# Feed-forward blocks of 8, 8 and 6 channel tiles in place of 6, 8 and 8 in a four-layer decoder trunk

## The chip, the cores and the metric

The kernel runs on one core of a Trainium2 chip. The metric is the device time of one execution in microseconds (us), lower is better. Each time is the median of several executions; the span is that of one execution taken by the hardware profiler.

## The reference, cut to what matters

The program computes one inference step of a four-layer trunk for 512 prompt tokens and 64 sample tokens (576 in all, model width 1024). Layer i has a mixer of its own (gated MLP, convolution, latent attention, gated MLP), then a feed-forward network, and a post-norm behind each:

```
s1, a1, g1, s2, a2, g2 = split(silu(c) @ ada_w[i] + ada_b[i])      # adaLN: 1024 x 6144 weights
x = LN(ALPHA * x + g1 * mixer(x * (1 + a1) + s1))
h = x * (1 + a2) + s2
x = LN(ALPHA * x + g2 * ((silu(h @ wg) * (h @ wu)) @ wd))           # wg, wu: 1024 x 2816, wd: 2816 x 1024
```

Everything is float32.

## The kernel before, in words

**Layout.** Activations lie with channels on the 128 partitions and the 576 tokens along the free axis, in two halves of 288. A channel tile is 128 channels: the model has 8, the feed-forward's inner width 22. A float32 value is split into an upper and a lower part (w_hi, w_lo; h_hi, h_lo; a_hi, a_lo), and a product is three matmuls for each 128 channels of depth: upper by upper, upper by lower, lower by upper.

**Feed-forward.** `GU` (line 56) cuts the 22 inner tiles into three blocks of (first tile, count). For each block `gate_up` makes the gated activations (a_hi, a_lo, one slot for each tile of the block, 8 at most), and then a down-projection multiplies them by that block's rows of wd and adds the 8 output tiles to xa: 8 tiles x 2 halves = 16 products, whose depth is the block's count. Behind blocks 0 and 1 this is `down` (TensorE line 1298, VectorE line 2955), behind block 2 it is `down_norm` (lines 1446 and 2826), which feeds the norm as well, or `down_last` in the last layer (lines 1524 and 2885).

**Tiles.** Tiles 0 to 3 (below `PAIRED_FROM`) are computed directly. Each later tile is "paired": `paired_products` (line 1572) forms the gate and the up result of both token halves from seven products of depth 4 instead of eight. It needs sums and differences of the weights, which VectorE (`form_sums`, `form_last`, `form_low`, lines 3005 to 3032), ScalarE (`ffn_gates`, line 2262) and GpSimd (`forms_early`, `forms_late`, lines 1045 and 1072) make one tile ahead. VectorE's `paired` (line 3048) combines the seven banks; ScalarE and GpSimd write a_hi and a_lo of the tile before (`gated_upper`, line 2253, `gated_lower`, line 1064). Ahead of a tile's first bank VectorE waits for the a_lo of the tile before (line 3055).

**Block ends.** The down-projection begins with `late_products` (line 1279): the first two output tiles, both halves, go over all depth but the block's last tile, and only then over that last tile. GpSimd splits two units of wd ahead of the last tile's a_lo (lines 1106, 1107) and the others behind it.

**Last down-projection and norm.** TensorE's order in `down_norm` is: output tiles 0 to 3, both halves; tiles 4 to 7, half 0; four statistics matmuls; tile 4, half 1, in two parts with the rest of half 0's statistics between them (wait on part_ready, line 1501); tiles 5 to 7, half 1. VectorE adds each product to xa (`add_norm`, line 2730: one instruction for half 0, three for half 1, lines 2739 to 2744) and sums xa and its squares over the channel tiles (`sums`, line 2748, `squares`, line 2752; the squares are ScalarE's). Then come `Stats`, `normalise` and `first_half` (lines 2758 to 2806), the last of which makes h_lo, on which the next layer's first products wait (`first_four`, line 1357).

**Weights.** All weights go through five slots of 1024 words a partition. The class `Plan` (line 544) writes the order of the units beforehand, with the count of finished products that frees each slot. SyncE's one queue issues the loads in that order (`load_to`, line 824), GpSimd splits them (`split_to`, line 993: line 998 the upper part, line 1001 the lower). A unit of wd has 1024 words where the block has 8 tiles, 768 where it has 6.

**adaLN.** The 24 "pairs" of a layer's adaLN product (each 1 MB of weights, eight recorded matmuls) run in the feed-forward of the layer before. `ada_groups(l)` (line 67) says behind which tile how many of them run on TensorE, beside four at the start and the rest in the next layer. Four buffers hold their weights. `ada_asked` (line 86) tells SyncE how far to load them behind each tile's weights: by the groups done two tiles before, so that a buffer's reader has passed.

**Residuals.** ScalarE scales xa for the coming addition (`residuals`, line 2167), 16 pieces, of which the last four run in tiles 4 and 5 of block 0.

Of the kernel before, what the change touches and what calls it, by code (L numbers as in the profile page):

```python
# [52 lines left out]
ADA_FIRST = 4  # L53


GU = ((0, 6), (6, 8), (14, 8))
PAIRED_FROM = 4
QK = KT // 2
HALF_UNIT = UNIT // 2
# [7 lines left out]
def ada_groups(l):  # L67

    if l % 3 == 1:
        return {5: 4, 11: 3, 15: 2}, 3  # L70
    if l % 3 == 2:
        return {5: 4, 9: 4, 13: 4, 17: 4}, 4
    return {5: 4, 9: 4, 13: 4, 17: 3, 20: 3}, 2


def ada_behind(l, m):
# [4 lines left out]
def ada_used_by(l, m):  # L81

    return ADA_FIRST + sum(n for t, n in ada_groups(l)[0].items() if t <= m)


def ada_asked(l, m):
# [6 lines left out]
    last = max(done)  # L93
    apart = any(last < first <= m for first, _ in GU)
    return ada_used_by(l, m - 2) + (ADA1 if apart else min(ADA1, m - last))
# [54 lines left out]
def half_cols(h):  # L150
    return slice(h * HALF, (h + 1) * HALF)


def trunk(nc, A, O):
    ctx = ExitStack()
    with ctx:
# [179 lines left out]
        ms = Place(h_at, HB, "mla-h2")  # L336
# [270 lines left out]
        def plan_down_norm(w, k0, kt, by_half=False):  # L607
            us = [plan.unit(wcols(w, k0, k0 + kt, m * P, P)) for m in range(4)]
            if by_half:
                plan.product(4)  # L610
            for u in us:
                plan.product(1 if by_half else 2, u)
            us = [plan.unit(wcols(w, k0, k0 + kt, m * P, P)) for m in range(4, KT)]
            plan.product(4)
            for u in us:
                plan.product(1, u)
# [72 lines left out]
        def plan_ffn(l):  # L689
            wg, wu, wd = A["ffn_w_gate"][l], A["ffn_w_up"][l], A["ffn_w_down"][l]  # L690
            for n, (first, count) in enumerate(GU):
                for m in range(first, first + count):
# [21 lines left out]
                if n < 2:  # L714
                    plan_down_all(wd, first, count)
                    plan.mark[l, "d", n] = len(plan.srcs)
            plan_down_norm(wd, GU[2][0], GU[2][1])
            plan.mark[l, "end"] = len(plan.srcs)
# [53 lines left out]
        def paired_tiles(n):  # L772

            first, count = GU[n]
            return range(max(first, PAIRED_FROM), first + count)
# [43 lines left out]
        def _(sp):  # L819
# [21 lines left out]
            def ada_to(l, end):  # L841

                while AP.n < ADA_PAIRS * l + min(ada_ring(l) if l else ADA_PAIRS, end):
                    p = AP.n - ADA_PAIRS * l
                    g, k = divmod(p, KT)
                    if l == 0:
                        buf, full, _, free = ada_place(p)
                        sp.wait_ge(ada_used, free)
                    else:
                        buf, full = ada_slot(l, p), ada_full1[p % ADA1]  # L850
                        if p >= ADA1:
                            sp.wait_ge(ada_used, AP.n - ADA1 + 1)
                    sp.dma_start(buf.unsqueeze(1), wcols(A["ada_w"][l], k, k + 1, g * 2048, 2048)).then_inc(full, 16)
                    AP.up()
# [13 lines left out]
            def ffn(l):  # L868

                if l + 1 < DEPTH:  # L870
# [3 lines left out]
                    ada_to(l + 1, 3)  # L874
                    for n, (first, count) in enumerate(GU):
                        for m in range(first + (first == 0), first + count):
# [115 lines left out]
        def _(pool):  # L992
# [89 lines left out]
            def ffn(l):  # L1082

                for n in range(len(GU)):
                    ms = paired_tiles(n)
# [1010 lines left out]
        def _(act):  # L2096
# [70 lines left out]
            def residuals(t, n0=0, n1=2 * KT):  # L2167

                act.wait_ge(h_ready, 4 * (t + 1))
                for n in range(n0, n1):  # L2170
                    h, m = divmod(n, KT)
                    fn(xa[:, m, half_cols(h)], xa[:, m, half_cols(h)], ACT.Identity,
                       scale=ag[:, t, m:m + 1], bias=ab[:, t, m:m + 1]).then_inc(xa_ready, 1)
# [35 lines left out]
            def gate(q, b, func, **kw):  # L2209

                act.wait_ge(acc_free, G.n - 2 + BANKS)
                act.wait_ge(acc_ready, G.n + 1)
                fn(sg[:, q, :], pb[:, b, 0:HALF], func, **kw).then_inc(sg_ready, 1)
                G.up(2)

            def first_gates():

                for q in range(2):
                    gate(q, G.n % BANKS, ACT.Silu)
# [7 lines left out]
            def upper_gate(l, m):  # L2227

                ug, _ = paired_units(l, m)
                form_raw(ug)  # L2230
                fn(w_hi[:, plan.slot[ug], :], w_raw[:, plan.slot[ug], :], ACT.Copy).then_inc(form_hi, 1)

            def upper_up(l, m):

                _, uu = paired_units(l, m)
                form_raw(uu)
                fn(w_hi[:, plan.slot[uu], HALF_UNIT:], w_raw[:, plan.slot[uu], HALF_UNIT:], ACT.Copy
                   ).then_inc(form_hi, 1)

            def upper_sums(l, m, q, free=None):  # L2240

                _, uu = paired_units(l, m)
                act.wait_ge(form_sum, 3 * q + 2)
                if free is not None:
                    act.wait_ge(*free)
                for e in (1, 0):
                    fn(w_hi[:, SLOTS - 1, e * HALF_UNIT:(e + 1) * HALF_UNIT], pb[:, sum_banks[l][e], :], ACT.Copy  # L2247
                       ).then_inc(form_hi, 1)
                act.wait_ge(form_s3, q + 1)
                fn(w_hi[:, plan.slot[uu], 0:HALF_UNIT], w_raw[:, plan.slot[uu], 0:HALF_UNIT], ACT.Copy  # L2250
                   ).then_inc(form_hi, 1)
# [10 lines left out]
            def ffn_gates(n, l):  # L2262

                t, ms = 2 * l + 1, paired_tiles(n)
                free = plan.sums_free[l, n]
                free = free[1] if isinstance(free, tuple) else plan.freed[free]
                first, _ = GU[n]
                if n == 0:
                    first_gates()
                    act.wait_ge(t_sum, 3 * l + 1)  # L2270
                    fn(t1_hi[:], t1_raw[:], ACT.Copy).then_inc(t_hi, 1)
                    residuals(t, 0, 3)
                    act.wait_ge(t_sum, 3 * l + 2)
                    fn(t3_hi[:], t3_raw[:], ACT.Copy).then_inc(t_hi, 1)
                    gate(0, G.n % BANKS, ACT.Silu)
                    residuals(t, 3, 6)
                    gate(1, G.n % BANKS, ACT.Silu)
                    upper_gate(l, ms[0])
                    residuals(t, 6, 9)
                    gate(0, G.n % BANKS, ACT.Silu)  # L2280
                    act.wait_ge(t_sum, 3 * l + 3)
                    act.wait_ge(acc_ready, plan.mark[l, "turned"])
                    fn(h_hi[:, 0:QK, half_cols(1)], hf[:, 1], ACT.Copy).then_inc(t_hi, 1)
                else:
                    upper_gate(l, ms[0])
                upper_up(l, ms[0])
                upper_sums(l, ms[0], FQ.n, free)
                if n == 0:
                    residuals(t, 9, 12)
                    gate(1, G.n % BANKS, ACT.Silu)  # L2290
                for m in ms:
                    act.wait_ge(form_sum, 3 * FQ.n + 3)
                    fn(s4_hi[:], s4_raw[:], ACT.Copy).then_inc(form_hi, 1)
                    if n == 0 and m == ms[0]:
                        act.wait_ge(t4_made, l + 1)
                        act.wait_ge(t_lo_dve, 2 * l + 2)
                        fn(t4_hi[:], t4_raw[:], ACT.Copy).then_inc(t_hi, 1)
                    act.wait_ge(acc_free, BANKS + G.n)
                    act.wait_ge(acc_ready, G.n + 1)
                    fn(sg[:, 0, :], pb[:, G.n % BANKS, 0:HALF], ACT.Copy).then_inc(pair_kept, 1)  # L2300
                    if m != ms[0]:
                        gated_upper(m - 1 - first)
                    if n == 0:
                        residuals(t, 12 + 2 * (m - ms[0]), 13 + 2 * (m - ms[0]))
                    if m != ms[-1]:
                        upper_gate(l, m + 1)
                        upper_up(l, m + 1)
                        upper_sums(l, m + 1, FQ.n + 1)
                    for e in range(2):
                        act.wait_ge(acc_free, BANKS + G.n + 5 + e)  # L2310
                        fn(sg[:, e, :], sg[:, e, :], ACT.Silu).then_inc(sg_ready, 1)
                    if n == 0:
                        residuals(t, 13 + 2 * (m - ms[0]), 14 + 2 * (m - ms[0]))
                    G.up(7)
                    FQ.up()
                gated_upper(ms[-1] - first)
# [1395 lines left out]
```

## Time and profile before

| | |
|---|---|
| time, median of 3 runs | 3018.11 us (3015.66 to 3021.75) |
| profiled execution, its own time | 3020.06 us |
| its span | 3018.3 us |
| TensorE clock granted, mean | 0.991 of full |
| DMA | 354.84 MB, mean 118 GB/s |

Read it so: the profiled execution is 1.95 us above the median, and its span 1.8 us below its own time. A matmul's end is modelled and overlaps the next one's start; the distance from start to start is what it costs. "Idle before" counts from the end of the engine's last instruction. PE is TensorE's matmul, PEld its weight load, DVE VectorE, ACT ScalarE, POOL GpSimd; a q behind an engine's name (DVEq) is its sequencer. Line numbers are those of the kernel.

### The profile page before, as it was taken

What the parts mean: (1) busy time and instruction counts of PE and PEld (TensorE: products, weight loads), DVE (VectorE), ACT (ScalarE), POOL (GpSimd) and SP (SyncE); (2) the same over time, 40 slices, a digit from 0 to 9 for tenths busy, and PEclk for the clock granted to TensorE, in tenths of its full rate; (3) what the DMA queues carried; (4) which work ended last, traced back from release to release, by engine and by line L of the source; (5) the groups of instructions that cost most, each with busy time, mean ns of one, the idle gap of its engine ahead of it and who ended that gap; (6) DMA issues with size and microseconds to landing.
All of it is one profiled execution on the core that took longest, in us unless ns stands there. A gap on an engine that the chain in (4) does not pass through costs nothing.

```text
span 3018.3 us, 53505 instructions
## 1 busy us (share of the span) xinstructions
PE 2910.3 (96%) x21220; PEld 2680.0 (89%) x21220; DVE 1639.8 (54%) x3129; ACT 914.7 (30%) x1789; POOL 1739.0 (58%) x1193
## 2 busy tenths in 40 slices
PE   6999999999999999999989999999999999999997
PEld 4789989999977799999976588999997999899997
DVE  3253674636563774636565547463663536856363
ACT  2220142414220342414233314241432302424141
POOL 2446547758656456858620045685764465478685
PEclk8999999999999999999999999999999999999999
DMA  6633434343344534444321334444422333222332
GB/s 232 243 111 91 125 109 160 94 124 100 98 126 126 183 113 161 147 139 148 96 66 47 94 122 136 148 141 140 140 78 79 97 94 102 65 84 85 85 98 74
DMA packets 450485, 354.84 MB, mean 118 GB/s; under 512 B 26120, under 2 KB 424832, under 8 KB 437933
## 3 DMA queue, kind: packets, MB, share of 16 engines
q1 hardware_dynamic: 435744, 324.79, 34.8%
q10 hardware_dynamic: 14493, 26.63, 3.0%
q8 instruction: 169, 2.77, 0.4%
q14 instruction: 79, 0.65, 0.1%
HBM read 337.86 MB, written 5.25 MB: 114 GB/s over the span
## 4 chain that ended last, share of the span: by engine, by line
PE 46%; issue 23%; POOL 18%; POOLq 8%; DVE 3%; DVEq 1%; ACT 1%; SPq 1%; DMA 0%; ACTq 0%
PE pb L1162 45%; POOL w_lo L1001 15%; POOLq L1000 7%; POOL prod L1027 1%; POOL diag L1010 1%; DVEq L3017 0%; POOL t_raw L1091 0%; POOLq L1095 0%; POOLq L1093 0%; PE pb L1999 0%; DVE pr L3080 0%; POOLq L1053 0%; POOL w_lo L1043 0%; SPq L953 0%; POOL w_hi L998 0%
## 5 line engine op out<-in xcount | busy, mean ns | idle before, releaser
L998 POOL TENSOR_SCALAR w_hi<-w_raw 128x1024 fp32r<-128x1024 f32 (+2 forms) x272 | 298.1, 1096 | 753.9 <-DMA w_raw<-in_gmlp_w_in 281.0
L1001 POOL TENSOR_TENSOR w_lo<-w_raw,w_hi 128x1024 fp32r<-128x1024 f32 (+2 forms) x272 | 647.7, 2381 | 44.7 <-issue 44.7
L1162 PE MATMUL pb<-a_hi,w_hi 128*128 128x288 f32 x2176 | 594.3, 297 | 2.1 <-DVEq L3349 1.9
L1162 PE MATMUL pb<-a_lo,w_hi 128*128 128x288 f32 x2176 | 589.2, 295 | 0.0
L1162 PE MATMUL pb<-h_hi,w_hi 128*128 128x288 f32 x2144 | 562.7, 298 | 16.2 <-DVE pb L2988 5.6
L1162 PE MATMUL pb<-h_lo,w_hi 128*128 128x288 f32 x2144 | 543.6, 295 | 0.0
L1043 POOL TENSOR_TENSOR w_lo<-w_raw,w_hi 128x512 fp32r<-128x512 f32 x288 | 377.6, 1334 | 154.5 <-DVE s_raw L3024 69.0
L1162 PEld LDWEIGHTS pb<-h_hi,w_hi 128*128 128x128 f32 x2144 | 391.8, 188 | 31.1 <-DVEq L2814 8.0
L1162 PEld LDWEIGHTS pb<-a_hi,w_hi 128*128 128x128 f32 x2176 | 408.7, 188 | 9.0 <-POOL a_lo L1068 4.2
L1162 PEld LDWEIGHTS pb<-a_lo,w_hi 128*128 128x128 f32 x2176 | 409.1, 188 | 0.7
L1162 PEld LDWEIGHTS pb<-h_lo,w_hi 128*128 128x128 f32 x2144 | 388.0, 188 | 0.0
L1162 PE MATMUL pb<-h_hi,w_lo 128*128 128x288 f32 x2144 | 357.2, 295 | 5.9 <-POOL w_lo L1001 3.3
L1162 PE MATMUL pb<-a_hi,w_lo 128*128 128x288 f32 x2176 | 352.6, 295 | 0.4
L1162 PEld LDWEIGHTS pb<-h_hi,w_lo 128*128 128x128 f32 x2144 | 308.5, 188 | 8.2 <-POOL w_lo L1001 4.0
L1162 PEld LDWEIGHTS pb<-a_hi,w_lo 128*128 128x128 f32 x2176 | 310.3, 188 | 1.1 <-POOL w_lo L1001 1.1
L2740 DVE SCALAR_TENSOR_TENSOR xa<-pb,gate,xa 128x288 f32<-128x288 f32 (+1 forms) x288 | 137.7, 479 | 268.5 <-PE pb L1162 267.5
L1162 PE MATMUL pb<-t_hi,w_hi 128*128 128x288 f32 x864 | 236.6, 297 | 7.1 <-DVE pr L3069 7.1
L1162 PE MATMUL pb<-t_lo,w_hi 128*128 128x288 f32 x864 | 237.1, 296 | 0.0
L1162 PEld LDWEIGHTS pb<-t_hi,w_hi 128*128 128x128 f32 x864 | 162.2, 188 | 8.3 <-issue 7.9
L1162 PEld LDWEIGHTS pb<-t_lo,w_hi 128*128 128x128 f32 x864 | 162.6, 188 | 0.0
L1051 POOL TENSOR_TENSOR w_raw<-w_raw 128x512 f32<-128x512 f32 x72 | 95.6, 1328 | 104.9 <-DVE pb L3015 103.9
L2247 ACT ACTIVATE w_hi<-pb 128x512 fp32r<-128x512 f32 x144 | 78.3, 596 | 246.3 <-DVE pb L3018 147.4
(377 smaller groups left out, 4906.3 us busy)
## 6 DMA issues: line engine op xcount, KB each, us to landing
ada_w<-in_ada_w SPq DMA_DIRECT2D x80, 1024.0 KB, 7.3
w_raw<-in_ffn_w_gate SPq DMA_DIRECT2D x88, 512.0 KB, 3.8
w_raw<-in_ffn_w_up SPq DMA_DIRECT2D x88, 512.0 KB, 3.8
w_raw<-in_gmlp_w_in SPq DMA_DIRECT2D x64, 512.0 KB, 4.1
w_raw<-in_ffn_w_down SPq DMA_DIRECT2D x64, 512.0 KB, 4.3
w_raw<-in_gmlp_w_out SPq DMA_DIRECT2D x32, 512.0 KB, 4.8
w_raw<-in_ffn_w_down SPq DMA_DIRECT2D x32, 384.0 KB, 3.8
w_raw<-in_conv_w_pw SPq DMA_DIRECT2D x24, 512.0 KB, 4.0
```

The source lines that it names most:

```text
L998: nc.gpsimd.tensor_scalar(w_hi[:, s, 0:w], w_raw[:, s, 0:w], 1.0, 1.0, ALU.mult, ALU.mult).then_inc(split_hi, 1)
L1000: pool.drain()
L1001: nc.gpsimd.tensor_tensor(w_lo[:, s, 0:w], w_raw[:, s, 0:w], w_hi[:, s, 0:w].bitcast(F32), ALU.subtract).then_inc(split_lo, 1)
L1010: last = nc.gpsimd.tensor_tensor(diag[:, m % 2, q], mask4[:].unsqueeze(1).to_broadcast([P, TG, QC]), w4[:, q, m, :].unsqueeze(2).to_broadc ...
L1027: nc.gpsimd.tensor_tensor(prods[m % 2][:], win, one(wdT, m).unsqueeze(1).unsqueeze(1) .to_broadcast([P, DEC_B, DEC_T, CW]), ALU.mult).then ...
L1043: nc.gpsimd.tensor_tensor(out, src, hi.bitcast(F32), ALU.subtract).then_inc(done, 1)
L1051: nc.gpsimd.tensor_tensor(w_raw[:, su, 0:HALF_UNIT], w_raw[:, sg_, 0:HALF_UNIT], w_raw[:, su, 0:HALF_UNIT], ALU.subtract)
L1162: return nc.tensor.matmul(out, lhsT, rhs, start=start, stop=stop)
L2247: fn(w_hi[:, SLOTS - 1, e * HALF_UNIT:(e + 1) * HALF_UNIT], pb[:, sum_banks[l][e], :], ACT.Copy).then_inc(form_hi, 1)
L2740: last_ = v.scalar_tensor_tensor(out=y, in0=ps[:, 0:w], scalar=gp, in1=y, op0=ALU.mult, op1=ALU.add)
```

## The change

The blocks become tiles 0 to 7, 8 to 15 and 16 to 21. Block 0 has four paired tiles instead of two, block 2 six instead of eight. The adaLN groups that stood behind tile 5 stand behind tile 7, the new end of block 0; the later ones move by one or two tiles, so that with two of the three groupings one stands behind tile 15, the end of block 1, and with the third (l % 3 == 1) one did not stand at block 1's end before and does now. The sum of pairs is unchanged. The two conditions in ScalarE's `ffn_gates` keep the residuals at the first two paired tiles, now that block 0 has four.

```diff
--- before.py
+++ after.py
@@ -53,7 +53,7 @@
 ADA_FIRST = 4
 
 
-GU = ((0, 6), (6, 8), (14, 8))
+GU = ((0, 8), (8, 8), (16, 6))
 PAIRED_FROM = 4
 QK = KT // 2
 HALF_UNIT = UNIT // 2
@@ -67,10 +67,10 @@
 def ada_groups(l):
 
     if l % 3 == 1:
-        return {5: 4, 11: 3, 15: 2}, 3
+        return {7: 4, 11: 3, 15: 2}, 3
     if l % 3 == 2:
-        return {5: 4, 9: 4, 13: 4, 17: 4}, 4
-    return {5: 4, 9: 4, 13: 4, 17: 3, 20: 3}, 2
+        return {7: 4, 11: 4, 15: 4, 18: 4}, 4
+    return {7: 4, 11: 4, 15: 4, 18: 3, 20: 3}, 2
 
 
 def ada_behind(l, m):
@@ -2300,7 +2300,7 @@
                     fn(sg[:, 0, :], pb[:, G.n % BANKS, 0:HALF], ACT.Copy).then_inc(pair_kept, 1)
                     if m != ms[0]:
                         gated_upper(m - 1 - first)
-                    if n == 0:
+                    if n == 0 and m < ms[0] + 2:
                         residuals(t, 12 + 2 * (m - ms[0]), 13 + 2 * (m - ms[0]))
                     if m != ms[-1]:
                         upper_gate(l, m + 1)
@@ -2309,7 +2309,7 @@
                     for e in range(2):
                         act.wait_ge(acc_free, BANKS + G.n + 5 + e)
                         fn(sg[:, e, :], sg[:, e, :], ACT.Silu).then_inc(sg_ready, 1)
-                    if n == 0:
+                    if n == 0 and m < ms[0] + 2:
                         residuals(t, 13 + 2 * (m - ms[0]), 14 + 2 * (m - ms[0]))
                     G.up(7)
                     FQ.up()
```

## Rows read from the trace of the kernel before

**Rows 1.** Page, part 1: busy us (share of the span) and instructions of each engine

```profile
PE 2910.3 (96%) x21220; PEld 2680.0 (89%) x21220; DVE 1639.8 (54%) x3129; ACT 914.7 (30%) x1789; POOL 1739.0 (58%) x1193
```

**Rows 2.** Windows, down-projection and paired tiles: length; busy (instructions) PE, PEld, DVE, ACT, POOL; PEclk; DMA

```profile
626.00:675.00 49.00, 49.00 (x372) 49.00 (x371) 11.10 (x32) 2.13 (x3) 26.36 (x17) 1.00 0.51 151
676.00:756.00 80.00, 80.00 (x606) 78.34 (x606) 54.15 (x102) 39.08 (x78) 65.52 (x56) 1.00 0.33 99
```

**Rows 3.** Waits of TensorE, layer 0, 485 to 768: who <- whom: us, times, longest

```profile
PE pb L1162 <- DVE pr L3059: 0.4, 1, 0.4
```

**Rows 4.** Waits of TensorE, layer 0's last down-projection and norm, 768 to 845

```profile
PE pb L1162 <- DVEq L2814: 0.7, 1, 0.7
PE pb L1162 <- DVE xa L2744: 0.7, 1, 0.7
PE pb L1162 <- DVEq L2756: 0.3, 1, 0.3
```

**Rows 5.** Waits of TensorE, the same stretch of layer 2, 2191 to 2292

```profile
PE pb L1162 <- DVE bst L3132: 4.0, 1, 4.0
PE pb L1162 <- DVEq L2814: 2.9, 3, 1.1
```

**Rows 6.** Timeline of VectorE, block 0's down: start, us, what, [idle before]

```profile
510.66 0.52 DVE L2740 SCALAR_TENSOR_TENSOR xa<-pb,gate,xa 128x288 f32<-128x288 f32 x1 [1.49 <-PE pb L1162]
513.06 0.23 DVE L2739 TENSOR_TENSOR pb<-pb,gate 128x64 f32<-128x64 f32 x1 [1.88 <-PE pb L1162]
```

**Rows 7.** Timeline of VectorE, layer 0's last down-projection

```profile
789.94 0.52 DVE L2740 SCALAR_TENSOR_TENSOR xa<-pb,gate,xa 128x288 f32<-128x288 f32 x1 [2.28 <-PE pb L1162]
793.14 0.23 DVE L2739 TENSOR_TENSOR pb<-pb,gate 128x64 f32<-128x64 f32 x1 [2.68 <-PE pb L1162]
...
807.35 1.15 DVE L2755 TENSOR_REDUCE part<-sq 128x288 f32<-128x864 f32 x1
```

**Rows 8.** Groups of VectorE, 793.1 to 808.6: busy us, mean ns | idle before

```profile
L2740 DVE SCALAR_TENSOR_TENSOR xa<-pb,gate,xa 128x288 f32<-128x288 f32 (+1 forms) x5 | 2.5, 499 | 0.8 <-PE pb L1162 0.8
```

**Rows 9.** Timeline of TensorE, layer 0's last down-projection and first norm products

```profile
805.58 1.13 PE L1162 MATMUL pb<-part,ones 128*128 128x288 f32 x4
...
808.59 0.75 PE L1162 MATMUL pb<-part,ones 128*128 128x288 f32 x2 [0.28 <-DVEq L2756]
...
822.58 0.90 PE L1162 MATMUL pb<-h_hi,w_hi 128*128 128x288 f32 x4
```

**Rows 10.** Timeline of VectorE, layer 0's norm, same columns

```profile
820.41 1.71 DVE L2805 TENSOR_TENSOR h_lo<-hf,h_hi 128x1152 fp32r<-128x1152 f32 x1 [0.63 <-ACT h_hi L2155]
...
824.41 0.22 DVE L2744 TENSOR_TENSOR xa<-xa,pb 128x64 f32<-128x64 f32 x1
```

**Rows 11.** Timeline of VectorE, layer 3, the end

```profile
2998.06 0.23 DVE L2739 TENSOR_TENSOR pb<-pb,gate 128x64 f32<-128x64 f32 x1 [1.85 <-PE pb L1162]
```

**Rows 12.** Timeline of GpSimd, layer 3, the end

```profile
3000.93 2.37 POOL L1126 TENSOR_TENSOR yt<-yt,fgb 128x1024 f32<-128x1024 f32 x1 [26.73 <-ACT yt L2193]
```

**Rows 13.** Timeline of GpSimd, end of block 2 in layer 0

```profile
770.32 1.58 POOL L1068 TENSOR_TENSOR a_lo<-pr,a_hi 128x288 fp32r<-128x288 f32 x2
```

**Rows 14.** Groups of GpSimd by form: busy us, mean ns | idle before

```profile
L1001 POOL TENSOR_TENSOR w_lo<-w_raw,w_hi 128x1024 fp32r<-128x1024 f32 x228 | 572.0, 2509 | 37.4 <-issue 37.4
...
L1001 POOL TENSOR_TENSOR w_lo<-w_raw,w_hi 128x768 fp32r<-128x768 f32 x36 | 67.5, 1876 | 5.9 <-issue 5.9
```

**Rows 15.** Page, part 6: DMA issues: count, KB each, us to landing

```profile
ada_w<-in_ada_w SPq DMA_DIRECT2D x80, 1024.0 KB, 7.3
```

**Rows 16.** Windows of layers 0 and 1, columns as in rows 2

```profile
470.00:476.00 6.00, 3.77 (x26) 3.57 (x27) 5.65 (x8) 3.36 (x7) 4.84 (x4) 1.00 0.36 123
476.00:480.00 4.00, 4.00 (x21) 4.00 (x20) 3.39 (x7) 1.37 (x4) 3.50 (x3) 0.57 0.09 24
1139.00:1145.00 6.00, 3.89 (x27) 3.69 (x28) 5.65 (x8) 3.37 (x7) 5.13 (x4) 1.00 0.25 68
1145.00:1149.00 4.00, 4.00 (x32) 4.00 (x31) 3.41 (x7) 1.56 (x4) 3.39 (x4) 1.00 0.29 83
```

## The prediction

> **What bounds the kernel now.** I began with the busy shares [rows 1]: TensorE is busy 96% of the span. The time is its work plus its waits, and a change that leaves its matmuls alone can move only the waits.
>
> Next, windows inside one feed-forward block [rows 2]. A down-projection of depth 8 and seven paired tiles in a row both run without a wait: 372 matmuls start in 49.0 us and 606 in 80.0, all 0.132 us apart. Then TensorE's waits from the end of block 0 to the end of block 2 [rows 3]: in layer 0 one of 0.4 us, inside block 1; the same view lists none in layers 1 to 3. So nothing waits at a block's end, with an adaLN quad behind it (layer 0, block 0) or without one (layer 0, blocks 1 and 2).
>
> Where a layer's last down-projection turns into the next layer's norm there are waits, and they end on VectorE: 0.7 + 0.7 + 0.3 = 1.7 us in layer 0 [rows 4] and at least 6.9 in layer 2 [rows 5]. This is the stretch whose matmuls the change thins out.
>
> **The change, part by part.** *Matmuls: same sum, other place.* The tiles stay 22, 18 of them paired, and the down-projections still take 22 tiles of depth per output. One product (one output tile, one half) costs 2.40 us at depth 6 (513.06 - 510.66) [rows 6] and 3.20 at depth 8 (793.14 - 789.94) [rows 7]. The down-projection behind block 0 gains 16 x 0.80 = 12.8 us per layer, all on the path, since TensorE does not wait there [rows 3]. The last one sheds 12.8 us of work. The question is how much of that shortens the path.
>
> *Last down-projection, layers 0 to 2.* The first 8 of its 16 products face an idle VectorE, which waits 2.28 and 2.68 us before their last adds [rows 7]. They save in full, 8 x 0.80. The other 8 (m = 4 to 7, half 0, then half 1) do not. From the add at 793.14 VectorE runs adds, sums and squares up to 808.50 (807.35 + 1.15), and of these 15.4 us it waits for TensorE only 0.8 in all, before its adds [rows 7, 8]. TensorE already waits for that end: 0.28 us on DVEq L2756 at 808.59 [rows 9]. At depth 6 its products come sooner, the 0.8 vanishes, and VectorE is full: 14.6 us, or 14.8 from the end of the product before the add. TensorE is there after four products, 4 x 2.40 = 9.6, and the 2.7 between 805.58 and the wait before 808.59, less three matmuls of 0.132: 2.3. That is 11.9, so it waits 2.9 us where it waited 0.3.
>
> Behind the squares VectorE goes through root, reciprocal and normalisation with ScalarE and has h_lo ready at 822.12, 13.6 us after 808.50 [rows 10]. TensorE needs 822.58 - 808.59 = 14.0 for statistics, second halves and the next sums [rows 9], at depth 6 21 matmuls or 2.8 us less, 11.2. So there is a second new wait, 2.3 us. It then meets the bank that the add ending at 824.63 frees [rows 10]; it waits 0.7 for it now [rows 4], and this add keeps its distance from the squares. From 793.14 to there the path shortens by 0.8 us only, while 8 x 0.80 = 6.4 us of work left. That is a loss of 5.6 us a stretch, in three layers **16.8 us**. Bounds for one stretch: 0 (VectorE keeps pace after all) and 6.4 (its own waits stay). I take 5.6, which the rows of this stretch give directly.
>
> *Last down-projection, layer 3.* There VectorE follows TensorE: it waits 1.85 us before the add at 2998.06 [rows 11]. The tail is GpSimd's eight passes from 3000.93 on, released through ScalarE [rows 12] by what VectorE does after that add, m = 6, half 1. Fifteen of sixteen products come before it; the last saves nothing. Loss **0.8 us**, bounds 0 and 1.6.
>
> *Cover at block ends.* The last tile's a_lo must be there when the late part of the down-projection starts. Block 2, with no quad behind it, now has 60 matmuls (7.9 us) ahead of that part instead of 84 (11.1). In layer 0 a_lo was done at 771.9 [rows 13], 4.4 us after the block's end at 767.5 (805.58 less 12 products of 24 matmuls at 0.132 [rows 9]), and that behind two depth-8 splits on GpSimd, which get shorter. Margin above 3 us: nothing. Were the cover gone, it would cost up to 1.5 us a layer. Block 0 has more cover than before, but no wait stood there to be removed: nothing.
>
> *GpSimd's splits.* The lower half of a split takes 2.5 us at depth 8 and 1.9 at depth 6 [rows 14]. Behind block 0 they grow, beside 6.4 us of matmuls per unit: hidden. The next mixer's units wait for slots that the second halves release, and these halves end sooner after the squares than now: nothing.
>
> *Four paired tiles in block 0, six in block 2.* Block 2 ran seven in a row without a wait [rows 2], so tiles 6 and 7 should run as well directly behind tile 5 as at the head of a block. I take 0, bounded by -1 and by one wait of 0.4 us [rows 3] for each of the 8 moved tiles, 3 us. The guard keeps ScalarE's residuals at tiles 4 and 5.
>
> *adaLN groups and queues.* Pairs, turns and copies stay as many. On SyncE's queue one load moves past two others: in layer 2 the last pair of group 20 is now asked for behind tile 21's weights, that is, as tile 20 begins. A tile lasts 84 x 0.132 = 11.1 us, a pair's load 7.3 [rows 15]: 3.8 to spare. If it were late, tile 21 would queue behind it, 2 us at most, once. GpSimd's queue keeps its order. VectorE's copy of a finished quad waits at the block's end, in front of adds that are due only behind the late part, 11 us on.
>
> **Sum.** Against the profiled execution's 3020.06 us: 12.8 x 4 more, 12.8 x 4 less, plus 16.8 + 0.8 = 3037.7. The median shown is 1.95 lower: I predict **3035.5 us**.
>
> **Rivals.** *A. The clock falls in the new waits.* In layer 0 TensorE was busy 3.8 of 6 us ahead of 476, and the next 4 us had a granted clock of 0.57 and 21 matmuls; in layer 1 it was busy 3.9 of 6 ahead of 1145, and the next 4 us had 1.00 and 32 [rows 16]. The levels are 1.2 and 2.4 GHz, and almost equal idling was followed by one and by the other. Eleven matmuls fewer are 1.5 us; one such dip in each norm stretch, at a place where TensorE sets the pace, gives +4.4: **3040**. For: the new waits add up to 5 us within 20. Against: a dip right behind the first is swallowed by the second. (The Trainium skill, "TensorE: Matmul & The Clock Gate", Part 1, has the throttled state as the default, which activity lifts; by that rule alone I would put this rival first. The trace agrees in layer 0 and not in layer 1.)
>
> *B. VectorE does not decide.* If its sums and squares are done before TensorE comes, the 12.8 us are saved whole, and the result is **3018**. Against: the 0.8 us of slack in 15.4, and TensorE's own wait on L2756 [rows 8, 9]. It needs 3 us less work on VectorE.
>
> *C. Faster: the split weights decide.* GpSimd's line L1001 alone is busy 572 us [rows 14]. If the norm stretches end on the next mixer's split units, shorter units in the last block free GpSimd and the slots earlier, and the waits go: 1.7 in layer 0, as much in layer 1, 6.9 in layer 2, 10.3 in all: **3008**. It decides if TensorE's waits there end on w_lo; the profile has them end on VectorE [rows 4, 5].
>
> *Not done at all* is excluded: planner and engines all read GU.
>
> **How the numbers follow.** Forecast 0.73, A 0.15, B 0.08, C 0.04. About 0.2% (6 us) is what a measurement of this kernel can tell from no change. Forecast and A are slower, 0.88; B is the same, 0.08; C is faster, 0.04. The low end takes off 7.5 us, 2.5 a stretch, should VectorE's run prove that much shorter: 3028. The high end has 3 x 6.4 + 1.6 (+3.2 on the forecast) and most of A's 4.4: 3042. Outside lie B, C and a little of A.
>
> **What would show it.** In each of the three stretches a wait on DVEq L2756 near 2.9 us, a new one on DVE h_lo L2805 near 2.3 and one on xa L2744 near 1.1; VectorE without a wait from the fourth half-1 add to the last squares; the down-projection behind block 0 at 51 us with no wait. Wrong would be L2756 under 1 us (B), waits on w_lo L1001 (C), or waits at block ends, in tiles 6 and 7 or on ada_w.

## The result, and the profile after

| | before | after |
|---|---|---|
| median of the runs made together, us | 3019.93 (4 runs, 3015.66 to 3022.20) | 3046.40 (4 runs, 3040.93 to 3047.44) |
| ratio, 95% interval | | 1.0085 (1.0073 to 1.0097) |
| profiled execution, us | 3020.06 | 3046.05 |
| its span, us | 3018.3 | 3044.2 |
| its mean granted clock | 0.991 | 0.987 |

The change makes the kernel some 26 us slower. The forecast was 3035.5 us with a range up to 3042: the sign was right, the size was not. The kernel before has a median 1.8 us above the one that the forecast started from, which explains a small part of the miss of 10.9 us.

First, the waits of TensorE in the changed kernel, over the stretch that [rows 4] shows of before (layer 0, 785 to 850), and then over layer 1's (1440 to 1545). Each row has who waited, for whom, the total, the times and the longest.

```profile
PE pb L1162 <- DVEq L2756: 3.0, 1, 3.0
PE pb L1162 <- DVE xa L2744: 1.2, 1, 1.2
PE pb L1162 <- DVE h_lo L2805: 0.8, 1, 0.8
PE pb L1162 <- DVEq L2814: 0.7, 1, 0.7
...
PE pb L1162 <- DVEq L2756: 3.0, 1, 3.0
PE pb L1162 <- DVE h_lo L2805: 1.6, 1, 1.6
PE pb L1162 <- DVE xa L2744: 1.3, 1, 1.3
PE pb L1162 <- DVEq L2814: 0.9, 1, 0.9
```

Layer 2's list has 3.0 for L2756, 1.7 for h_lo and 1.3 for xa. Before, in layer 0, the wait on L2756 was 0.3 us and the one on xa 0.7, and there was none for h_lo [rows 4, 9]. Forecast were 2.9 for L2756, 2.3 for h_lo and 1.1 for xa.

The VectorE timeline of the same stretch answers to [rows 7] and shows why (start, duration, instruction, and idle time before it in brackets):

```profile
799.06 0.23 DVE L2739 TENSOR_TENSOR pb<-pb,gate 128x64 f32<-128x64 f32 x1 [1.88 <-PE pb L1162]
799.20 0.44 DVE L2740 SCALAR_TENSOR_TENSOR xa<-pb,gate,xa 128x224 f32<-128x224 f32 x1
799.72 0.22 DVE L2744 TENSOR_TENSOR xa<-xa,pb 128x64 f32<-128x64 f32 x1
800.08 2.31 DVE L2750 TENSOR_REDUCE part<-xa 128x288 f32<-128x1152 f32 x1
802.31 0.50 DVE L2740 SCALAR_TENSOR_TENSOR xa<-pb,gate,xa 128x288 f32<-128x288 f32 x1
...
812.42 1.14 DVE L2755 TENSOR_REDUCE part<-sq 128x288 f32<-128x864 f32 x1
817.89 0.47 DVE L2768 TENSOR_TENSOR pb<-pb,sqt 128x288 f32<-128x288 f32 x1 [4.33 <-PE pb L1162]
...
827.48 1.42 DVE L2805 TENSOR_TENSOR h_lo<-hf,h_hi 128x1152 fp32r<-128x1152 f32 x1 [0.63 <-ACT h_hi L2155]
...
831.18 0.22 DVE L2744 TENSOR_TENSOR xa<-xa,pb 128x64 f32<-128x64 f32 x1
```

From the add at 799.06 to the end of the squares at 813.56 VectorE waits no more: 14.5 us, where 14.6 were forecast. The row at 817.89 is the one that I did not forecast. It is VectorE's first step on the statistics, and it waits 4.33 us for TensorE's eight statistics matmuls. In the kernel before it waited 2.33:

```profile
810.83 0.47 DVE L2768 TENSOR_TENSOR pb<-pb,sqt 128x288 f32<-128x288 f32 x1 [2.33 <-PE pb L1162]
```

The TensorE timeline of the changed kernel says why:

```profile
813.64 1.33 PE L1162 MATMUL pb<-part,ones 128*128 128x288 f32 x2 [2.97 <-DVEq L2756]
814.76 1.17 PE L1162 MATMUL pb<-xa,ones 128*128 128x288 f32 x2
815.73 1.17 PE L1162 MATMUL pb<-part,ones 128*128 128x288 f32 x2
816.68 1.17 PE L1162 MATMUL pb<-sq,ones 128*128 128x288 f32 x2
```

Four windows of the changed kernel have the granted clock beside it (length; busy us and instructions of PE, PEld, DVE, ACT, POOL; PEclk; DMA share; GB/s). They are the statistics of layer 0, two places in layer 2 behind the new waits and behind a wait of 3.8 us that was there before, and a place in layer 1 inside the first paired tile:

```profile
813.00:820.00 7.00, 6.36 (x19) 5.21 (x20) 2.04 (x4) 2.17 (x3) 0.00 (x0) 0.51 0.00 0
...
2270.00:2274.00 4.00, 3.59 (x17) 3.59 (x18) 3.51 (x10) 2.70 (x5) 3.84 (x4) 0.57 0.00 0
2304.50:2311.50 7.00, 6.16 (x29) 6.16 (x30) 5.05 (x11) 2.02 (x6) 5.76 (x4) 0.51 0.28 84
...
1151.00:1154.40 3.40, 3.40 (x17) 3.40 (x16) 2.69 (x6) 1.38 (x3) 2.76 (x3) 0.50 0.26 75
```

The kernel before, whose first statistics matmuls start at 808.59 [rows 9], had there the full clock and 45 matmuls in place of 19:

```profile
808.30:815.30 7.00, 6.72 (x45) 6.29 (x44) 3.89 (x6) 2.17 (x3) 0.00 (x0) 1.00 0.24 68
```

So the new waits stand where they were forecast, and behind them TensorE runs at 1.2 GHz for a while (granted clock 0.51 from 813 to 820), with work on it that VectorE waits for.

The down-projection behind block 0 and the end of layer 3 went as forecast. The down-projection behind block 0, with [rows 2] as its measure at depth 8, runs without a gap:

```profile
514.50:565.50 51.00, 51.00 (x389) 51.00 (x386) 11.50 (x32) 1.69 (x2) 23.54 (x15) 1.00 0.53 173
```

In layer 3 the last half-1 add but one still comes when TensorE lets it (at 3024.04, 1.05 us of idle time ahead of it), and GpSimd's tail starts 2.87 us behind it, as in [rows 11, 12] (3000.93 - 2998.06):

```profile
3026.91 2.34 POOL L1126 TENSOR_TENSOR yt<-yt,fgb 128x1024 f32<-128x1024 f32 x1 [20.90 <-ACT yt L2193]
```

### The profile page after: what moved, and what is told of

The parts are those of the page before. It is cut to its first block, busy times and chain, and to the rows that moved or that the text cites. A ratio compares the mean times of both kernels' runs of the same rounds, so it can differ in the third digit from the quotient of the medians.

```text
span 3044.2 us, 53505 instructions
## 1 busy us (share of the span) xinstructions
PE 2920.8 (96%) x21220; PEld 2690.8 (88%) x21220; DVE 1643.4 (54%) x3129; ACT 915.0 (30%) x1789; POOL 1735.9 (57%) x1193
## 4 chain that ended last, share of the span: by engine, by line
PE 46%; issue 23%; POOL 17%; POOLq 8%; DVE 4%; DVEq 1%; ACT 1%; ACTq 0%
PE pb L1162 45%; POOL w_lo L1001 14%; POOLq L1000 7%; POOL prod L1027 1%; POOL diag L1010 1%; DVEq L3017 0%; PE pb L1999 0%; DVE pr L3080 0%; POOLq L1095 0%; POOL t_raw L1091 0%; POOL w_lo L1043 0%; POOLq L1093 0%; POOL a_lo L1068 0%; POOLq L1053 0%; POOLq L1127 0%
## 5 line engine op out<-in xcount | busy, mean ns | idle before, releaser
L1001 POOL TENSOR_TENSOR w_lo<-w_raw,w_hi 128x1024 fp32r<-128x1024 f32 (+2 forms) x272 | 649.3, 2387 | 45.0 <-issue 45.0
```

The costliest lines, as they stand in the source:

```text
L1001: nc.gpsimd.tensor_tensor(w_lo[:, s, 0:w], w_raw[:, s, 0:w], w_hi[:, s, 0:w].bitcast(F32), ALU.subtract).then_inc(split_lo, 1)
```

## The experiments

There are sixteen runs, each timed in five rounds beside the kernel before on the same chip, in four groups: e1 to e4, e5 to e8, e9 to e12, and e13 to e16. The kernel before had medians of 3021.77, 3020.00, 3020.32 and 3020.86 us in them. Differences in us below are between medians of one group. Ratios are to that kernel, with 95% intervals.

### Is it the depth of the last block? (e1, e2)

```diff
-GU = ((0, 8), (8, 8), (16, 6))
+GU = ((0, 8), (8, 6), (14, 8))     # e1
+GU = ((0, 8), (8, 7), (15, 7))     # e2
```

e1, blocks of 8, 6 and 8:

> Blocks of 8, 6 and 8: block 0 as in the changed kernel, the short block in the middle, so the last down-projection has depth 8 again. Theory (the loss comes from the depth of the down-projection that feeds the norm, where VectorE is full): nothing is lost, 3020 us plus or minus 3, wait on DVEq L2756 0.3 us, no wait on DVE h_lo L2805. Rival (four paired tiles behind the first one, or the moved quads, cost time themselves): 3026 to 3030, with waits on pr L3059 and half-clock stretches in block 0.

e2, blocks of 8, 7 and 7:

> Blocks of 8, 7 and 7: the last depth halfway. A product takes 2.79 us. Theory: eight products shed 3.2 us a stretch, VectorE's 0.8 us of slack is saved, 2.4 are lost, so 3 x 2.4 + 0.4 = 7.6 us more than before, 3027; wait on L2756 1.1 us, on h_lo L2805 under 1. If the half-clock stretches need waits near 3 us, the 9 us that the changed kernel lost beyond my sum are absent here; if they come by position in time alone, 3030 to 3036. Rival (any shorter last block costs the same): 3045.

e1 took 3021.95 us, ratio 1.0000 (0.9991 to 1.0009); e2 3027.61 us, 1.0023 (1.0014 to 1.0032). With the six-tile block in the middle the loss is gone, though block 0 is as deep as in the change and the downs behind it as long. At depth 7 the wait on L2756 is 1.5 us at its longest (1.1 was expected) and the loss 6 us (7 by the ratio), where 7.6 were expected; at depth 6 it is 3.0 us and 24 to 28 us. The loss is not proportional: from depth 7 to 6 it grows by more than twice what it grows from 8 to 7.

### Is it VectorE's work? (e6, e7)

Both kernels shorten four reductions in the feed-forward's norms, so that the statistics leave out channel tiles 1 to 3:

```diff
-                sums(0, 0, 4, 0)
+                sums(0, 0, 1 if e % 2 else 4, 0)
...
-                squares(0, 0, 4, 0, 1)
+                squares(0, 0, 1 if e % 2 else 4, 0, 1)
```

and the same for half 1. On the changed kernel:

> The changed kernel with the four long reductions of the feed-forward's down_norm (two sums and two squares over channel tiles 0 to 3) reading one channel tile in place of four: the norm's statistics leave out tiles 1 to 3. VectorE gets some 7 us back in each of the three stretches where the last block ends. My theory (VectorE is full there and costs 5.6 us per stretch, and the half-clock stretches follow from the new waits): the waits on L2756 fall from 3.0 us to under 0.5, no half-clock stretch is left in the norm stretches, and the time is 3021 to 3027 us. Rival (the stretch is long because TensorE has two fewer channel tiles to work on while the norm runs, whatever VectorE does): the time stays over 3038.

On the kernel before:

> The same cut (the norm's statistics leave out channel tiles 1 to 3) in the kernel before, as a control. My theory (VectorE is just not late there, waits of 0.3 us): 3017 to 3022 us, a gain of at most 1 us per stretch. Rival (VectorE's work is on the path in the kernel before as well, so that e6 would gain by it without the change): 3010 or less.

e6 took 3031.36 us, 1.0037 (1.0023 to 1.0051); e7 3019.27 us, 0.9991 (0.9982 to 1.0000). The control says that VectorE's reductions hold up nothing that can be measured in the kernel before (at most 5 us by the interval). In the changed kernel the cut takes away 13 us (e5, the changed kernel in the same group, took 3044.24), but not the 17 to 23 that I expected. The waits of TensorE in e6's layer 0 (its whole span from 485 to 860) show what is left:

```profile
PE pb L1162 <- DVE h_lo L2805: 1.7, 1, 1.7
PE pb L1162 <- DVE xa L2744: 1.2, 1, 1.2
```

L2756 is gone from the list, h_lo is not. That expectation was wrong where the prediction had been right: the second wait does not come from VectorE being full. It comes from TensorE having 21 matmuls fewer between the squares and h_lo, while VectorE and ScalarE go through the same serial steps. Two effects, then, and lighter reductions mend one of them. The expectation that no stretch at half clock would be left failed too: behind layer 1's waits of 1.7 us for h_lo and 1.3 us on xa, e6 has a granted clock of 0.60 from 1500 to 1507.

### Can VectorE's order be mended? (e4, e12)

```diff
                     if not by_half:
+                        if m == 3:
+                            sums(0, 0, 4, 0)
                         add_norm(e, m, 1)
...
-                sums(0, 0, 4, 0)
+                if by_half:
+                    sums(0, 0, 4, 0)
```

On the changed kernel:

> The changed kernel with VectorE's sum over tiles 0 to 3, half 0, moved ahead of the add of tile 3, half 1, where VectorE waits for TensorE. Theory (VectorE's run from 793.14 on sets the end): 2.3 us leave the run in each of three stretches, wait on L2756 from 3.0 to 0.7 us, 6 to 8 us faster than the changed kernel, 3038 to 3040, a little less if half-clock stretches go too. Rival (the weights or ScalarE set the end): 3046.

On the kernel before:

> The kernel before with VectorE's first sums taken ahead of the add of tile 3, half 1, so that it uses its 1.9 to 2.7 us waits there. A candidate to beat both kernels. If VectorE has some 2 us more to spare there, the 0.3 us waits on L2756 go and the time falls by 1 to 3 us. By e7 (VectorE's reductions cut down, 0.9991) it gains nothing that can be measured: 3019 to 3022 by a kernel before of 3020 to 3022.

e4 took 3041.38 us, 1.0064 (1.0050 to 1.0078), and its waits on L2756 are 2.1 us in all three stretches: 0.9 us less than in the changed kernel, 2.7 in all, where 2.3 each were expected. VectorE waits only 1.9 us ahead of the add of tile 3, half 1 (the row at 799.06 above), and the sum takes 2.3, so the add comes later, and ahead of its next add VectorE waits again (1.00 us at 800.32 in e4). e12 took 3019.89 us, 0.9997 (0.9988 to 1.0006), with its L2756 wait still at 0.3. It does not beat the kernel before.

### Blocks or adaLN groups? (e10, e11)

e10 is the changed kernel with the old `ada_groups`, e11 the kernel before with the new one:

```diff
-        return {5: 4, 11: 3, 15: 2}, 3
+        return {7: 4, 11: 3, 15: 2}, 3
...
-        return {5: 4, 9: 4, 13: 4, 17: 4}, 4
-    return {5: 4, 9: 4, 13: 4, 17: 3, 20: 3}, 2
+        return {7: 4, 11: 4, 15: 4, 18: 4}, 4
+    return {7: 4, 11: 4, 15: 4, 18: 3, 20: 3}, 2
```

> The changed kernel with the adaLN groups where they were (behind tiles 5, 11, 15 and so on) and only the blocks changed. My theory (all of the loss is in the norm stretches): 3044 to 3046 us, as the changed kernel. Rival (quads at the block's end or the 10.6 us transfers cost something): 3038 or less.

> The kernel before with the new adaLN groups and the old blocks. My theory (moving pairs costs nothing): within 2 us of the kernel before. Rival: 5 us or more slower.

e10 took 3043.94 us, 1.0084 (1.0069 to 1.0099); e11 3018.75 us, 0.9993 (0.9984 to 1.0002). All of the loss comes from the blocks; the groups cost nothing.

### The missing microseconds: the clock (e3, e5, e9, e13, e15)

e5 and e15 are the changed kernel again, as controls:

> The changed kernel itself, beside the three variants of this call. If the part of the loss above the 17 us of waits (some 8 us) belongs to the change, the ratio to the kernel before is again 1.008 to 1.009 (24 to 27 us). If that part was an accident of the first four runs, the ratio falls to 1.006 (17 to 19 us).

> The changed kernel once more, as the same-call control of e13: 3043 to 3046 us, mean granted clock 0.988.

They took 3044.24 us, 1.0080 (1.0066 to 1.0094), and 3048.83 us, 1.0086 (1.0073 to 1.0100). The loss of 24 to 28 us is no accident, though e15 came out above its expected 3046. Over all runs, those at the same mean granted clock can be compared: at 0.989 the kernel before averages 3023.2 us (11 runs) and the changed one 3042.1 (4 runs); at 0.988 it is 3026.5 (4) and 3044.3 (2). That is 18 to 19 us. But the clock itself is lower in the changed kernel, 0.9876 on average over 14 runs against 0.9905 over 68. That comparison alone does not say what lowers it.

The fillers are matmuls whose sums the next products overwrite. They keep TensorE busy while it waits:

```diff
+            def idle_products(n, bank, free, count, slot=None):
+                pe.wait_ge(free, count)
+                for i in range(n):
+                    if slot is None:
+                        mm(pb[:, bank, 0:P], ones[:], ones[:], i == 0, i == n - 1)
+                    else:
+                        mm(pb[:, bank, 0:HALF], w_hi[:, slot, 0:P], a_hi[:, 0, 0:HALF], i == 0, i == n - 1)
...
                     if k0 == 0:
+                        if kt < KT:                            # e3: if not by_half
+                            idle_products(20, BANKS + X.n % BANKS, aux_free, X.n + 1, slots[0])
                         pe.wait_ge(part_ready, PT.n + 3)
...
                     else:
+                        if t and t % 2 == 0:                   # e3 and e13, not e9
+                            idle_products(7, G.n % BANKS, acc_free, G.n + 1)
                         pe.wait_ge(*lower_count)
```

> The changed kernel with 20 matmuls of no use (2.6 us) ahead of the wait on L2756 and 7 small ones (about 1.2 us) ahead of the wait on h_lo L2805 in the norms behind the feed-forwards: TensorE works where it would wait. Theory (part of the loss is the half clock that those waits bring): no half-clock stretch near 813, 1496, 1513 and 2270 us, and 3039 to 3043 instead of 3046. Rival (those stretches are swallowed by the next wait and cost nothing): 3046. Rival (the filler itself holds the path): over 3048.

> The changed kernel with 20 idle matmuls (into a bank that the next products overwrite) ahead of the wait on L2756 and 7 small ones ahead of the wait for h_lo, in the three stretches behind the feed-forward only. In e3 the 20 matmuls stood in the norms behind the gMLP mixers as well, where the wait is only 0.3 us, so they cost 2 x 2.3 = 4.6 us there. Clock theory (some 6 us of the loss are half-clock stretches that follow the new waits; the rest, 17.6, is the waits): 3038 to 3040 us by a kernel before of 3020 to 3022, a ratio of 1.0055 to 1.0065, with a mean granted clock of 0.990 or more where the changed kernel has 0.988. Rival (the clock falls elsewhere just as often, so filling the waits changes nothing): 3044 to 3046.

> The changed kernel with both fillers, in the three feed-forward norms only: 20 idle matmuls ahead of the wait on L2756 and 7 small ones (1.7 us in e3) ahead of the wait for h_lo. In e9 the small ones were in fact missing, and its h_lo waits of 1.7 to 2.5 us stood. Clock theory: no half-clock stretch in the norm stretches, a mean granted clock of 0.990 to 0.991, and 3038 to 3040 us by a kernel before of 3020, ratio 1.0058 to 1.0066. Rival (the clock above the waits costs nothing more, and the gap of 24 us has another cause): 3043 to 3046, ratio 1.0078 or more.

e3 took 3043.36 us, 1.0076 (1.0062 to 1.0090), but its 20 matmuls also stood in the two norms behind the gMLP mixers, where TensorE waits only 0.3 us. There they only delayed the statistics: VectorE's wait for them was 4.37 and 4.42 us instead of 2.33, 4.1 us in all. e9 took 3041.35 us, 1.0066 (1.0052 to 1.0080), above its expected 3040. Contrary to its expectation it had no filler for h_lo, and that made it the more telling: with the first wait filled the statistics ran at full clock, and the clock fell behind the second wait. Windows of e9, the statistics of layer 0 and the places behind the h_lo waits of layers 0 to 2:

```profile
813.00:820.00 7.00, 6.65 (x44) 6.21 (x44) 3.94 (x5) 2.17 (x3) 0.00 (x0) 1.00 0.27 74
829.00:836.00 7.00, 6.04 (x25) 6.04 (x26) 5.96 (x12) 3.26 (x6) 6.84 (x4) 0.52 0.43 113
1515.00:1518.00 3.00, 2.42 (x11) 2.42 (x12) 2.51 (x9) 2.88 (x6) 2.84 (x3) 0.56 0.00 0
2273.00:2276.00 3.00, 3.00 (x17) 3.00 (x16) 2.66 (x6) 1.76 (x4) 2.84 (x3) 0.52 0.03 5
```

e13 fills both waits: 3035.10 us, 1.0050 (1.0036 to 1.0063), against 1.0086 (1.0073 to 1.0100) for the same kernel without fillers in the same group. The intervals are apart. It is also below the 3038 to 3040 that I expected. Its windows over the statistics of layer 0 and the norm of layer 1, and VectorE's first step on the statistics of layer 0:

```profile
813.00:820.00 7.00, 7.00 (x49) 6.68 (x48) 4.61 (x6) 2.28 (x4) 0.00 (x0) 1.00 0.32 93
1495.50:1502.50 7.00, 7.00 (x52) 6.84 (x51) 5.22 (x7) 2.92 (x5) 1.05 (x1) 1.00 0.41 113
```

```profile
814.61 0.47 DVE L2781 TENSOR_TENSOR pb<-pb,sqt 128x288 f32<-128x288 f32 x1 [2.33 <-PE pb L1162]
```

VectorE waits 2.33 us for the statistics instead of 4.33. Where TensorE had waited for VectorE ahead of the statistics, this wait tells whether they ran at full clock (2.33), so it can be counted, three feed-forward norms to a profiled execution. (In e7 TensorE does not wait there, VectorE is ahead of it, and its wait is 2.71 us in all three, at a granted clock of 1.00.) Behind an unfilled wait of 3.0 to 4.1 us on L2756 it was longer than 2.33, from 3.05 to 4.33, in 15 of 18 norms (the changed kernel, e5, e8, e10, e15 and e16). Behind a filled one (e3, e9, e13, e14) it was 2.33 in all 12, and behind waits of 2.1 us and less (the kernel before, e1, e2, e4, e6) in all 15.

Doing 102 matmuls more by the profile's count (21322 and 21220), the kernel is 13.7 us faster than e15 by the medians, 10.9 by the ratios and 10.6 by the profiled spans (3037.4 and 3048.0).

### The same two prices in the kernel before (e8, e14, e16)

Here no block is moved. VectorE does two sums twice, so that TensorE has to wait in the same place; e14 adds the filler:

```diff
                 sums(0, 0, 4, 0)
+                if e % 2:
+                    dve.drain()
+                    sums(0, 0, 4, 0)
...
                 sums(0, 0, 4, 1)
+                if e % 2:
+                    dve.drain()
+                    sums(0, 0, 4, 1)
...
+                        if late == 1:                          # e14 only
+                            idle_products(28, BANKS + X.n % BANKS, aux_free, X.n + 1, slots[0])
                         pe.wait_ge(part_ready, PT.n + 3)
```

> The kernel before with the two sums over channel tiles 0 to 3 in the feed-forward's down_norm done twice: 4.6 us more of VectorE per stretch, in three stretches, with the blocks as they were. Theory of VectorE alone: the 0.3 us wait shows that nothing is to spare, so 3 x 4.6 = 13.8 us, 3035.6 us by a kernel before of 3021.8. Theory of VectorE and the clock: each wait of 2 us or more is followed by a stretch at half clock of 3 to 7 us, which costs another 1.5 to 3 us each, so 3040 to 3045. Rival (the slots of the moved blocks, not VectorE, set the loss): under 3028.

> The kernel before with the doubled sums of e8 and 28 idle matmuls (3.7 us) ahead of the wait on L2756, which was 4.0 us in e8. Clock theory: the half-clock stretches near 810, 1490 and 2247 us go, and the time falls from e8's 3042 to the price of VectorE's 13.8 us alone, 3034 to 3037. Rival: as e16.

> The kernel of e8 once more, as the same-call control of e14: 3040 to 3044 us, mean granted clock 0.987.

e8 took 3042.47 us, 1.0071 (1.0057 to 1.0086); e16, the same kernel, 3041.42 us, 1.0068 (1.0054 to 1.0082); e14 3034.82 us, 1.0048 (1.0034 to 1.0062). The intervals of e14 and e16 overlap a little, but the highest of e14's five runs (3036.29) lies below the lowest of e16's five (3036.63). The traces name the cause. e16's wait and the first of its statistics, at 1.17 us a pair, then e14's filler and the same statistics at 0.65:

```profile
809.85 1.33 PE L1162 MATMUL pb<-part,ones 128*128 128x288 f32 x2 [4.03 <-DVEq L2756]
810.97 1.17 PE L1162 MATMUL pb<-xa,ones 128*128 128x288 f32 x2
```

```profile
804.93 3.85 PE L1162 MATMUL pb<-a_hi,w_hi 128*128 128x288 f32 x28
809.19 0.75 PE L1162 MATMUL pb<-part,ones 128*128 128x288 f32 x2 [0.41 <-DVEq L2764]
809.78 0.65 PE L1162 MATMUL pb<-xa,ones 128*128 128x288 f32 x2
```

Three times 4.6 us of VectorE work should cost 13.8 us by the expectation. The traces show somewhat less to pay: from the add at the start of [rows 8] to the last squares VectorE takes 19.2 us in place of 15.4, 3.8 more, as it no longer waits 0.8 for TensorE, and TensorE's waits on L2756 are 4.0, 4.1 and 4.1 us, 12.2 in all. With the clock held up the doubled sums cost 14.0 us (3034.82 - 3020.86; interval 10 to 19), which fits either figure. Left alone they cost 20.6 and 22.5. Between e14 and e16 the clock adds 6.6 us to those 12.2 us of waiting.

e8's expectation also had a half-clock stretch behind each wait of 2 us or more. The counts above don't bear that out: e4's waits of 2.1 us were followed by statistics at full clock in all three norms, and 3 of the 18 longer waits were too.

## Why the prediction was right in sign and short in size

*Matmuls moved, blocks, adaLN groups and queues: as forecast.* The down-projections behind block 0 run at 389 matmuls in 51.0 us. There is no wait at a block's end and none on ada_w, and e11 puts the groups at nothing.

*VectorE full in the last down-projection: as forecast.* 14.5 us against 14.6, a wait of 3.0 against 2.9, in three layers. Moving the thin block (e1) took the loss away, halving the change in depth (e2) left a quarter of it, and thinning the reductions took the wait on L2756 away in the changed kernel (e6) and gained nothing measurable in the one before (e7), as that mechanism asks.

*The second and third wait: there, the second smaller than forecast.* h_lo 0.8 to 1.7 us against 2.3, and 2.5 in e9's layer 0; xa 1.2 to 1.3 against 1.1. The 0.8 of layer 0 is small for a bad reason: TensorE arrives late, because it came through the statistics at 1.2 GHz. In layer 2, whose statistics ran at full clock, h_lo was ready 13.3 us after the squares (2266.49 + 1.36 - 2254.59), where the forecast had 13.6:

```profile
2266.49 1.36 DVE L2805 TENSOR_TENSOR h_lo<-hf,h_hi 128x1152 fp32r<-128x1152 f32 x1 [0.61 <-ACT h_hi L2155]
```

*Tiles: nothing was forecast, about 1 us came.* Over the whole trace the waits on pr went up from 3.3 and 7.1 us (first fence) to 4.1 and 7.3 (second), in three more places. e1 has them too (4.0 and 7.3) and is not measurably slower:

```profile
PE pb L1162 <- DVE pr L3069: 7.1, 4, 1.8
...
PE pb L1162 <- DVE pr L3059: 3.3, 5, 0.9
```

```profile
PE pb L1162 <- DVE pr L3069: 7.3, 5, 1.8
...
PE pb L1162 <- DVE pr L3059: 4.1, 7, 0.9
```

*The step that failed is the price of the waits.* The sum took 5.6 us for each of the three stretches, with everything behind the waits at full clock, and had nothing for the clock; that was left to rival A. The words were that h_lo comes 13.6 us after the squares and that the add behind it "keeps its distance from the squares". In the changed kernel layer 0's h_lo is ready 15.3 us after the squares (827.48 + 1.42 - 813.56), because the eight statistics matmuls ran at half clock and VectorE sat through them; the add ends 17.8 us behind them (831.18 + 0.22), where it ended 16.1 behind before. e13, with the clock held up, loses 14.2 us (interval 11 to 19), which holds the 17.6 of the sum. What the sum lacked is what the filler gave back: 10.6 to 13.7 us by e13 against e15, and 6.6 by e14 against e16 in the kernel before. These do not agree better than that, since the stretches at half clock differ from one execution of a kernel to the next.

The profiled executions say where the miss lies. Take the stretch from the fourth half-1 add (793.14 before, 799.06 after, layer 0) to the end of the add behind h_lo (824.63 and 831.40). Over three layers it took 94.8 us before, and the sum had 92.4 for the changed kernel. It takes 91.3 in e13, so that at full clock the sum was about 1 us too dear, and 94.5, 96.9 and 95.4 us in three executions of the changed kernel (its own, e5 and e15): 3 to 6 us of half clock. The spans of these three are 8.3, 4.6 and 12.1 us above the sum's (3018.3 + 17.6 = 3035.9); 2.1, 4.5 and 3.1 us of that lie in the stretches and 6.2, 0.1 and 9.0 outside them. How much of the part outside comes from the waits, behind h_lo above all, is not shown.

*Rival A had the mechanism and was too cheap.* The forecast gave the clock a chance of 0.15 and left it out of the number; the upper end of the range held at most 4.4 us for it. That price was for one dip of 1.5 us in each norm stretch. Two things were wrong in it. It put the dip where only TensorE's own pace counts, while the first one falls on matmuls that VectorE waits for: 2.0 us in layer 0 and 1.2 in layer 1 (3.52 us in place of 2.33). And it let one dip stand for both waits, while e9 and layer 2 of the changed kernel show one behind the h_lo wait. The two windows of [rows 16] gave no reason for 0.15: nearly equal idling was followed by the lower clock once of twice. Behind the new waits of 3.0 to 4.1 us the lower clock followed 15 times of 18, but no trace of before had such a wait in this place to count. (The Trainium skill, "TensorE: Matmul & The Clock Gate", Part 1, says that the throttled state is the default and that activity lifts it. The traces agree in the main: behind the new waits the clock fell in 15 norms of 18, and behind waits in the same place filled with matmuls it fell in none of 12.)

*Rivals B and C* are out: the wait on L2756 is 3.0 us, and nothing in these stretches ends on w_lo L1001.

*The sum itself* has a slip of 0.2 us: 3037.7 less 1.95 is 3035.7, not 3035.5. It changes nothing here.

What stays open is the part of the miss outside the three stretches. The changed kernel also shows low clock in places before which nothing was changed, as at 1151 (clock 0.50) inside the first paired tile of layer 1, where the kernel before had 1.00 [rows 16]; the wait ahead of it, 1.8 us on pr L3069, is the same in both. e13 lost the clock near there too (0.83 from 1148 to 1152). Whether the change makes this likelier or it is chance wasn't tried.

## What to carry to other kernels

When TensorE is the bound, a shallower last block does not only save matmuls: it takes the cover from the serial work of the next norm, so look at the engine that has to keep pace with it, and give the thin block a place in the middle (e1). A wait of 3 to 4 us on TensorE cost more than its length here, about half as much again (6.6 us on 12.2, e14 and e16). Look first at the matmuls behind it that another engine waits for. If such a wait can't be removed, matmuls whose result nobody reads can fill it, placed only where the wait is at least as long as they are. They won back part of the loss; no kernel with them beat the kernel before.

## What was not expected of the hardware

- The matmuls of the statistics start 0.49 us apart a pair at full clock (in the kernel before, 809.18 to 809.66 to 810.15) and 0.97 at half (814.76 to 815.73), and the whole chain through VectorE moves with them: its wait is 2.33 us at full clock and 4.33 at half.
- VectorE's reductions do not scale with their elements: 128x1152 to 128x288 takes 2.3 us (4 tiles), 128x864 1.14 us (3 tiles), and in e6 128x288 0.44 us (1 tile). The four long ones take 9.1 of the 14.5 us that VectorE's run lasts in this stretch.
- Filling only the first of two waits left the low clock behind the second (e9: 1.00 at 813, 0.52 at 829), and the time fell only a little (1.0066, against 1.0080 to 1.0086 unfilled and 1.0050 with both filled).
- The same changed kernel was measured at mean granted clocks from 0.986 to 0.989 and 3040.9 to 3051.1 us; the kernel before at 0.988 to 0.993 and 3015.7 to 3028.2. Within one kernel the slower runs are those of the lower clock: the kernel before averaged 3026.5 us at 0.988 (4 runs) and 3018.9 at 0.992 (11).
